# Second block's attention: one part of gate products a step from step 32 on, dense rows' turn and up projection behind the last unit

### What does this kernel compute?

```python
ya = sparse_attention(aq, ak, av, iq, ik, iw, k_sel)      # 8 heads; each query attends to its 128 best keys
yb = diff_attention(bq, bk, bv, lam)                      # 4 heads of two softmaxes each, causal
yb = (rms_norm(yb, b_subln) * (1.0 - lam_init)).reshape(B, S, D_B)
g = sigmoid(gates + gate_bias); g_a, g_b = split(g, 2, axis=-1)
merged = g_a * (ya @ w_up_a) + g_b * (yb @ w_up_b)
x = x + merged @ w_out
```

### Which lines change?

`parts_at` gives three parts a step up to step 31 as before; then one in steps 32 to 47 (before: two in steps 32 to 48, then one), and two from step 48 on. With 96 parts done when step 32 begins, the gate products (y = 96 to 111) are spread over steps 32 to 47 at one a step, the turn (y = 112 to 119) falls in steps 48 to 51, which have no scores, and all sixteen parts of the dense up projection follow behind the last step. Before, the turn fell in steps 40 to 43, and thirteen of the sixteen parts in steps 44 to 51.

Block 6 is now treated like blocks 4 and 5: copied when its last head is done, into a tile `SBN` that held squares of the dense result earlier, and made into halves later; the halves of blocks 4, 5 and 6 are made at `TURN0` + 5, + 6 and + 7.

```diff
--- before.py
+++ after.py
@@ -3227,8 +3227,8 @@
                 if y in (TURN0 + 1, TURN0 + 5):
                     for i in (0, 1) if y == TURN0 + 1 else (2, 3):
                         act_block_split(("b2", l, i), OPH[:, 4:8, 128 * i:128 * i + 128], vc("sub", l))
-                if y in (TURN0 + 6, TURN0 + 7):
-                    act_value_split(l, y - TURN0 - 2)
+                if y in (TURN0 + 5, TURN0 + 6, TURN0 + 7):
+                    act_value_split(l, y - TURN0 - 1)
                 yield
 
         def dve_between(l):
@@ -3257,8 +3257,8 @@
                     for i in (0, 1) if y == TURN0 + 1 else (2, 3):
                         c = slice(128 * i, 128 * i + 128)
                         dve_block_split(("b2", l, i), OPL[:, 4:8, c], OPH[:, 4:8, c], vc("sub", l))
-                if y in (TURN0 + 6, TURN0 + 7):
-                    dve_value_split(l, y - TURN0 - 2)
+                if y in (TURN0 + 5, TURN0 + 6, TURN0 + 7):
+                    dve_value_split(l, y - TURN0 - 1)
                 at = gate_due(y, 2)
                 if at:
                     g, j = at
@@ -3292,7 +3292,7 @@
         Y16 = SM[:, 324:340].rearrange("p (i h) -> p i h", i=4)
         Z16 = SM[:, 340:356].rearrange("p (i h) -> p i h", i=4)
 
-        parts_at = lambda s: 3 if s < 32 else 2 if s < 49 else 1
+        parts_at = lambda s: 3 if s < 32 else 1 if s < 48 else 2
 
 
         best_at = lambda s: 1 if s in (0, 1, 2, 3, 15) else 2 - s % 2 if 18 <= s < 32 else 2 if 32 <= s < 38 else 0
@@ -3361,7 +3361,7 @@
 
             if blk < 4:
                 return copied["yb", l, blk], copied["yb", l, blk]
-            done = tidy["a2", l, blk] if blk < 6 else split_v["a2", l, blk]
+            done = tidy["a2", l, blk] if blk < 7 else split_v["a2", l, blk]
             return done, done
 
         def pe_pair_values(l, pair_):
@@ -3376,12 +3376,14 @@
 
         def value_of(blk):
 
-            return YT2[:, blk - 4] if blk < 6 else ps(OUT2).rearrange("p (g n) -> p g n", g=4)
+            if blk < 6:
+                return YT2[:, blk - 4]
+            return SBN.rearrange("p (g n) -> p g n", g=4) if blk == 6 else ps(OUT2).rearrange("p (g n) -> p g n", g=4)
 
         def act_value_split(l, blk):
-            if blk < 6:
+            A.wait_ge(*prod["gate", l, 7, 1])
+            if blk < 7:
                 A.wait_ge(*tidy["a2", l, blk])
-                A.wait_ge(*prod["gate", l, 7, 1])
             else:
                 A.wait_ge(*weighed["u", l, 8 * blk - 9])
             split_a.up(A.e.activation(OPH[:, 0:4, sparse_tokens(blk)], value_of(blk), ACT.Copy), ("a2", l, blk))
@@ -3493,10 +3495,10 @@
                                                     ps(OUT2).rearrange("p (h e) -> p h e", h=4),
                                                     a8[:, 32:36].unsqueeze(2).to_broadcast([128, 4, 128]), ALU.mult),
                                   ("yb", l, u.blk))
-                    if u.last_head and 4 <= u.blk < 6:
+                    if u.last_head and 4 <= u.blk < 7:
                         V.wait_ge(*weighed[u.full])
-                        tidy.up(V.e.tensor_copy(YT2[:, u.blk - 4], ps(OUT2).rearrange("p (g n) -> p g n", g=4)), ("a2", l, u.blk))
-                    if u.last_head and u.blk >= 6:
+                        tidy.up(V.e.tensor_copy(value_of(u.blk), ps(OUT2).rearrange("p (g n) -> p g n", g=4)), ("a2", l, u.blk))
+                    if u.last_head and u.blk == 7:
                         dve_value_split(l, u.blk)
                 if s >= 5:
                     u = units[s - 5]
```

### What does the profiler show before the change?

The page is one execution under the profiler, slowest core; times in us unless marked ns, Lnnn a source line. Parts: engine busy times, 40 slices in busy tenths (PEclk is TensorE's granted clock), DMA queues, the critical chain, the costliest instruction groups (busy, mean ns, idle before and its releaser), DMA issues.

```text
span 2256.4 us, 31283 instructions
## 1 busy us (share of the span) xinstructions
PE 2149.8 (95%) x12021; PEld 1684.0 (75%) x12021; DVE 1435.3 (64%) x2588; ACT 948.8 (42%) x1641; POOL 593.0 (26%) x366
## 2 busy tenths in 40 slices
PE   7999998789998999999999999999999999999999
PEld 4786787543436776777889999987677677899997
DVE  4844547722326877675687676769666765877674
ACT  4444544411114456445344333444554544434442
POOL 0111134010001554330003444245433200234450
PEclk9999999989999999999999999999999999999999
DMA  8217311599994232221324223232222123333321
GB/s 308 67 47 233 122 38 49 224 362 409 409 409 143 66 94 57 69 73 56 103 85 140 78 93 112 75 100 75 68 64 76 56 75 94 112 112 113 113 75 57
DMA packets 164267, 288.21 MB, mean 128 GB/s; under 512 B 13422, under 2 KB 103064, under 8 KB 164120
## 3 DMA queue, kind: packets, MB, share of 16 engines
q1 hardware_dynamic: 161824, 278.73, 36.5%
q0 software_dynamic: 1152, 4.19, 0.5%
q10 hardware_dynamic: 1144, 3.29, 0.4%
HBM read 281.98 MB, written 4.19 MB: 127 GB/s over the span
## 4 chain that ended last, share of the span: by engine, by line
PE 74%; DVE 14%; ACT 4%; DMA 3%; issue 3%; SPq 1%; POOL 0%; DVEq 0%; ACTq 0%
PE PS L766 19%; PE PS L768 19%; PE PS L767 19%; PE PS L2576 4%; PE PS L2617 2%; PE PS L1567 2%; PE PS L1549 2%; PE PS L2637 1%; PE PS L1559 1%; DMA AR<-in_w_mod_dram 1%; PE PS L3374 1%; DVE AL L948 1%; DVE CO L945 1%; SPq L4166 1%; DMA FM<-in_w_up_dram 1%
## 5 line engine op out<-in xcount | busy, mean ns | idle before, releaser
L754 POOL TENSOR_TENSOR WLO<-RAW,WHI 128x1024 fp32r<-128x1024 f32 (+1 forms) x95 | 230.2, 2426 | 520.9 <-ACT WHI L717 514.8
L766 PE MATMUL PS<-OPH,WHI 128*128 128x512 f32 x616 | 255.8, 415 | 5.4 <-DVE AR L1398 2.8
L717 ACT ACTIVATE WHI<-RAW 128x1024 fp32r<-128x1024 f32 (+1 forms) x196 | 204.8, 1050 | 130.5 <-PE PS L768 122.4
L768 PE MATMUL PS<-OPH,WLO 128*128 128x512 f32 x616 | 243.1, 395 | 0.0
L767 PE MATMUL PS<-OPL,WHI 128*128 128x512 f32 x616 | 242.5, 394 | 0.0
L766 PE MATMUL PS<-WHI,OPH 128*128 128x512 f32 (+2 forms) x568 | 225.5, 397 | 10.5 <-DVE OPL L2276 2.5
L766 PE MATMUL PS<-SIDEH,WHI 128*128 128x256 f32 x768 | 217.6, 283 | 1.8 <-DVE WLO L3782 1.8
L767 PE MATMUL PS<-SIDEL,WHI 128*128 128x256 f32 x768 | 217.3, 283 | 0.0
L768 PE MATMUL PS<-SIDEH,WLO 128*128 128x256 f32 x768 | 217.3, 283 | 0.0
L768 PE MATMUL PS<-WHI,OPL 128*128 128x512 f32 (+2 forms) x568 | 215.6, 380 | 0.0
L767 PE MATMUL PS<-WLO,OPH 128*128 128x512 f32 (+2 forms) x568 | 214.7, 378 | 0.0
(11 more groups left out here) (541 smaller groups left out, 4960.9 us busy)
## 6 DMA issues: line engine op xcount, KB each, us to landing
RAW<-in_w_in_dram SPq DMA_DIRECT2D x102, 512.0 KB, 3.7
RAW<-in_w_ffn_in_dram SPq DMA_DIRECT2D x48, 512.0 KB, 4.4
RAW<-in_w_ffn_out_dram SPq DMA_DIRECT2D x44, 512.0 KB, 4.9
XRAW<-in_w_ffn_in_dram SPq DMA_DIRECT2D x40, 512.0 KB, 6.2
RAW<-in_w_mod_dram SPq DMA_DIRECT2D x36, 512.0 KB, 4.8
ONCE<-in_w_down_dram SPq DMA_DIRECT2D x35, 512.0 KB, 15.8
RX<-in_w_gate_dram SPq DMA_DIRECT2D x29, 512.0 KB, 15.1
RAW<-in_w_out_dram SPq DMA_DIRECT2D x24, 512.0 KB, 3.5
```

The source lines that it names most:

```text
L717: hi.up(A.e.activation(q.fhi, q.flat, ACT.Copy), ("w", q.i))
L754: lo_p.up(G.e.tensor_tensor(q.flo, q.flat, q.fhi.bitcast(F32), ALU.subtract), ("w", q.i))
L766: T.e.matmul(o, a[0], b[0], start=first, stop=False)
L768: return T.e.matmul(o, a[1], b[0], start=False, stop=last)
```

### How long did it take before?

| | us |
|---|---|
| runs of the kernel before: median (lowest to highest of 3) | 2253.85 (2251.12 to 2254.5) |
| the profiled execution's own time | 2257.76 |
| its span | 2256.4 |
| TensorE busy in the span | 2149.8 (95%) |
| VectorE busy | 1435.3 (64%) |
| ScalarE busy | 948.8 (42%) |

### Did it help?

Run time went up by 0.6%.

The changed kernel took 2269.5 us in the median of five runs (2266.74 to 2271.15), the kernel before 2254.5 (2251.12 to 2260.31). The ratio over all runs is 1.006 with a 95% interval of 1.0045 to 1.0076: slower by 13.5 us, between 10 and 17. The two medians lie 15.0 us apart, which is inside that interval.

What follows compares the result with a forecast made beforehand. TensorE, busy 95% of the span, was taken as the bound, with VectorE nearly the limit in steps 32 to 39. The sparse up projection 6.0 us later a layer, twice, gave 2253.85 + 12.0 = 2265.8 us; own range 2260 to 2269.

Steps and rivals of the forecast that it cites:

- Steps 32 to 39: Eight parts leave, VectorE's search rounds stay; scores of units 40 and 41 start 3.9 us earlier, 10.9 us of work owed.
- three waits of about 3 us: TensorE waits in steps 32 to 39, ahead of the transposes of units 32, 34 and 36, about 3 us each.
- the second rival: TensorE's clock falls at the new waits, 1.7 us each behind the third and at the turn; 2269 to 2272.5 us; chance 0.13.
- the prediction's own signs of being wrong: No TensorE wait in steps 32 to 39, VectorE's scans far ahead of the divisions; or a clock below 1.00 there.
- Steps 40 to 47: One part of gate products a step; 5.9 us a pair of units, no TensorE wait over 0.3 us.
- The turn: Steps 48 to 51, without products to cover it: 7.3 us long with 2.2 us of TensorE waiting.
- Behind the last unit: All sixteen dense up projection parts take 21.9 us; sparse up projection starts 6.0 us later a layer; block 6 costs nothing.
- Sum: Whole kernel: twice 6.0 us, 12.0 us on 2253.85, giving 2265.8 us; chance 0.72.
- Faster: Rival: index search hides, waits of 1.12 and 2.50 us go, up to 3.6 us a layer; 2246.6 us; chance 0.05.
- No change: Rival: parts only change places, new waits in steps 32 to 39 under 3 us in all; 2253.85 us; chance 0.10.
- Slower still: Rival: clock falls behind the third wait and at the turn, 1.7 us each; 2269 to 2272.5 us; chance 0.13.

Runs made afterwards that it cites:

- the run with rounds to step 34: Changed kernel with VectorE's index-search rounds at two a step in steps 18 to 34, none in 35 to 37; ratio to the kernel before 1.0018.
- the run that thinned the rounds: Changed kernel with index-search rounds at two a step in steps 18 to 31, one a step in 32 to 36; ratio to the kernel before 0.9995.
- the last run: Changed kernel with index-search rounds at two a step in steps 22 to 31, one a step in 32 to 38; ratio to the kernel before 0.9974.

### Why was the prediction right, and where it was off?

**Steps 32 to 39** took the time worked out. VectorE's row of work set the end: its reciprocals for step 38 came 1008.57 - 982.72 = 25.85 us behind the scores of unit 32 (forecast 25.8), the scores of unit 40 29.06 us (forecast 29.0). The runs that moved the rounds show that it was these. The step that failed is "three waits of about 3 us": they measured 2.79, 1.16 and 2.51 us in the first layer, and the second was absent in the second layer. Part of it was the sum, as the prediction's own terms give 1.12 + 10.9 - 3.9 = 8.1 us of idle time and not 9; the larger part was the clock. It had fallen behind the first wait (0.75 over 994.40 to 1001.30, some 1.7 us of full-speed work), so TensorE's own work filled more of the time that VectorE set: 6.46 + 1.7 = 8.2 us. No time was lost by that, as the second rival had said of the first two waits. But a clock below 1.00 in these windows was one of the prediction's own signs of being wrong, and it was there: 0.94 in the first layer, 0.87 in the second.

**Steps 40 to 47**: no wait, as forecast, and 22.99 us for the four pairs (1011.78 to 1034.77) against 4 x 5.9 = 23.6; the first two pairs, with shorter weights still in their transposes, were mis-sized by 0.3 to 0.4 us each.

**The turn**: waits of 1.90 us, forecast 2.2, in the places named (the copies and the bank); its whole length 7.7 us, forecast 7.3, as the work in it was 5.8 us and not 5.1. That the sum comes within 0.2 us owes something to luck: 0.6 us too much in the pairs and 0.4 too little at the turn cancelled in part.

**Behind the last unit**: 1064.36 - 1042.48 = 21.88 us, forecast 21.9, and no wait at the sparse up projection. Block 6 cost nothing.

**Sum**: 5.84 us in the first layer, forecast 6.0. The second paid 7.4, since the clock fell behind the third wait; that is the term I had at nothing and gave to the second rival, and it measured 1.6 us in one layer of two. With it the timeline has 13.2 us for both layers, the runs 13.5, my sum 12.0. The time, 2269.5, lies 3.7 us above the 2265.8 forecast; 0.65 of that is the kernel before, whose median was 2254.5 in the five runs, 1.2 are the timeline's, and the rest is less than these runs can tell. The Trainium skill, "TensorE: Matmul & The Clock Gate", section "HAM oscillation — how this bites in real kernels", describes a kernel in which every burst of matmuls starts at the half clock behind a wait for a transfer that is mostly longer than the waits here; the traces here agree behind some waits and not behind others of the same length (2.79 us: yes in both layers of the changed kernel, no in the first layer of the run with rounds to step 34).

**The rivals.** *Faster* fell, and by its own condition: VectorE's work had to be 6 us shorter, and the run that thinned the rounds met it and went under the kernel before in that stretch (76.3 us against 78.9). *No change* fell with 6.5 us of waits against the 3 it needed. *Slower still* came true in part: of the four places that it names in two layers (behind the third wait, and at the turn) the clock fell in one, behind the third wait of the second layer, and was 1.00 at both turns. The time alone would not choose: 2269.5 lies above the forecast's own range, which ended at 2269, and inside the rival's.

### What carries over to other kernels?

Before work is taken off the busiest engine in a stretch, look at what it was covering: here one part a step had hidden a search on VectorE, which set the pace as soon as the cover was half gone. Read the other engine's work between two points that both streams pass, in order; that row of durations gave the new length to a tenth of a microsecond. And a change that loses this way may be half of a good one: the second half was to move the other engine's work to steps where the first engine is the bound. The Trainium skill, "Perfetto Trace Analysis", section "Optimization Strategy", says that performance may be improved by interleaving stretches whose most-contended engine differs; the last run agrees, with 0.9974.

### What did the runs show that I had not expected?

The clock fell behind some waits of 1.6 to 3.1 us, in stretches where TensorE was busy most of the time, and not behind others as long. Behind the last wait of a stretch, where no other engine sets the pace any more, one such fall cost 1.6 us (84.7 against 86.3 and 81.6 against 83.2 for the two layers of one execution; 79.0 against 80.9, of which 0.35 us is a longer wait). VectorE's place for more work was also narrower than its busy share says: one round more in every odd step from 23 to 31 was free, one more each in steps 19 and 21 cost 0.7 us a layer, and with those in steps 10 to 17 besides the price was 5 to 7.
